# Scores of two heads in one matmul by zero-padded queries, opening constants asked for earlier, and a new order of steps on every engine

## The chip, the cores and the metric

The kernel runs on the 8 cores of one Trainium2 chip. Each core takes 2048 of the 16384 prompt tokens, the 512 tokens ahead of them (the halo, whose keys, values and convolution inputs its first tokens need), and one of the eight sample streams of 16 tokens. The cores share no results during the run. The metric is the device time in microseconds (us) of the slowest core. Engines: PE is TensorE (matmul), ACT ScalarE, DVE VectorE, POOL GpSimd and SP SyncE; the last two mostly issue DMA transfers.

## What is computed

One layer of a streaming encoder with three residual parts, each normalised before and after (D_MODEL 1024, 8 heads of 64, FFN 4096):

```python
q, k, v, ga, gb = split(rms_norm(x, g_mix_pre) @ w_in)       # 1024 -> 5 x 512
u = ga * sigmoid(gb)
a = band_attn(q, k, v, table)          # chunks of 64, each sees itself and 8 chunks before
c = silu(group_layer_norm(depthwise_conv(u_ext, w_dw) + b_dw))   # causal, width 31
x = x + rms_norm(concat(rms_norm(a, g_attn), rms_norm(c, g_conv)) @ w_out, g_mix_post)
x = x + rms_norm(mem_attn(rms_norm(x, g_mem_pre), mk, mv) , g_mem_post)   # 4 heads of 256, 256 memory tokens
x = x + rms_norm(square(relu(rms_norm(x, g_ffn_pre) @ w_up)) @ w_down, g_ffn_post)
```

Inside the band attention, for each head h and query, s = q_h . k_h / 8 + table_h[distance], p = softmax(s), o = p @ v_h. The outputs are the new x of prompt and samples, and the rolling key, value and convolution buffers.

## The kernel before

A core's tokens are worked off in groups: four of 512 (g = 0 to 3, four tiles of 128 each), the sample stream (SAMPLE = 4, 16 rows) together with group 0, and the halo (HALO = -1), of which only k, v, ga and gb are made. The program is a list of named steps with keys, such as `("q", g, oc)` or `("S", g, pi, hg, jt)`; a step has a part on each engine that takes part in it. The steps lie in four streams: 0 the main line, 1 the convolution, 2 the writing of results, 3 the FILL stream, which holds the memory keys and values and then the FFN, one group behind the main line. The table TURNS says for PE, ACT, DVE and SP how many steps it takes of which stream in turn. So every engine has a fixed order and executes in it; a step that isn't ready holds up all that stand behind it on its engine. Engines wait for each other by semaphores only.

The steps that the change and the prediction speak of:

- `na`, `nt`: norm of a tile on ACT, transposition on PE (L836) into the one bank PT, and the scaled copy on DVE (L1352), which frees PT. Third key 0 is the mixer's norm, 2 the FFN's (whose target is hnB).
- `gb`, `ga`, `q`, `k`, `v`, `kt`, `vt`: the projection through w_in, weights as moving or stationary side (L773, L779). k4, q4 and so on below are those of the sample stream, k-1 and v-1 those of the halo.
- `more`, `ebd`: loads of small constants by SP, among them `anti` into tC, from which DVE makes `jb` (L1323); the table of the bias (tabp, two tiles `ebd` 3 and 4) comes by SP and is split on DVE (L1334, L1339, L1341).
- `usp`: u is staged and sent back by SP in 16 DMAs to the tile U, with channels on partitions (L1656); `cv` are the 16 groups of 9 shift matmuls on U (L930), for group 0 once the U of the group and of the halo is there; `cvo`, `cpA` to `cpD`, `cpT` are the tail of the convolution: normalisation and activation of a tile on DVE and ACT, and its transposition on PE (L947).
- `S`: scores of one key tile jt for four heads (hg) of one query tile pi (L891); `PV`: probabilities times values (L908); `AN`: norm of the attention's output, transposed on PE (L917).
- `wo1`, `wo2`: the output projections of mixer and memory attention (L779); `up`, `dn`: the FFN (L773 and L1017).
- Weights come in blocks of 1 MB into a ring of 5 slots (s_ring), loaded by POOL (L1725) in the order in which PE uses them first; a load waits for the last reader of the block that had its slot. Other loads are issued by SP, or by POOL ahead of the ring's later blocks (`caches`).

The scores before, four matmuls of 64 rows and 128 columns per step, and PV's head order that goes with it:

```python
for h in range(hg, 8, 2):
    hp, base, first = h // 2, (h % 2) * 64, pos(h) % 4 * 128
    m = mm(out[0:kr, first:first + nq], lhsT=kb[base:base + 64, hp, slot, 0:kr],
           rhs=qT(g)[base:base + 64, hp, pi * 128:pi * 128 + nq], start=True, stop=True)
```

PSUM: PA has four banks (in two pairs), PB three, PT one; a step that takes a bank waits until what was in it has been read.

## Time and profile before

| what | value |
|---|---|
| time, median of 3 runs (lowest to highest) | 1414.77 us (1413.86 to 1414.77) |
| time of the profiled execution | 1409.19 us |
| its span in the trace (slowest core) | 1407.7 us |
| spans of the 8 cores | 1389.6 to 1407.7 us |
| PE busy | 1119.6 us, 80% |
| ACT busy | 773.4 us, 55% |
| DVE busy | 575.8 us, 41% |
| POOL busy | 105.8 us, 8% |

The span is the time from the first to the last instruction of the core that took longest; the time of the execution is 1.5 us more. The runs that are compared were not profiled, and their median is 5.6 us, or 0.4%, above the profiled execution. Busy shares are means over the whole span; the rows further down go by stretches.

### The profile page before, as it was taken

Reading aid. Unit: us, or ns where it says so; the run is one execution under the profiler, and the core shown is the slowest. Engines: PE = TensorE matmul, PEld = TensorE weight load, DVE = VectorE, ACT = ScalarE, POOL = GpSimd, SP = SyncE. Lnnn points to the kernel's source line nnn. Section 1 sums busy time; section 2 is a strip of 40 time slices with the busy share of each in tenths; the row PEclk is TensorE's granted clock in tenths of the full one; section 3 lists DMA queues with packets and bytes.
Section 4 is the critical chain, followed back from the end, with each engine's and each line's share of the span. In section 5 each row is a group of like instructions: output and inputs, shape, how many; then the busy total and the mean of one; then the engine's idle time right before and its main releaser. Section 6 shows DMA issues by size and latency. Waiting matters only on the chain.

```text
span 1407.7 us, 21115 instructions; the slowest of 8 cores (1389.6 to 1407.7 us)
## 1 busy us (share of the span) xinstructions
PE 1119.6 (80%) x6977; PEld 561.7 (40%) x7088; DVE 575.8 (41%) x811; ACT 773.4 (55%) x1608; POOL 105.8 (8%) x126
## 2 busy tenths in 40 slices
...
GB/s 197 166 96 105 105 71 53 34 135 56 137 202 110 4 85 164 112 91 119 174 198 64 168 121 111 144 155 184 194 224 129 60 94 135 157 173 219 155 157 94
DMA packets 153546, 181.27 MB, mean 129 GB/s; under 512 B 20610, under 2 KB 138288, under 8 KB 153408
## 3 DMA queue, kind: packets, MB, share of 16 engines
...
## 4 chain that ended last, share of the span: by engine, by line
PE 53%; ACT 16%; DMA 12%; issue 9%; DVE 6%; SPq 4%; ACTq 1%; DVEq 0%; POOLq 0%
PE p_PB L1017 13%; PE p_PB L773 11%; PE p_PA L773 10%; PE p_PA L779 7%; DMA s_ring<-wdn 3%; PE p_PA L891 3%; SPq L1656 3%; PE p_PA L930 3%; ACT s_junk L1069 2%; DMA s_U<-s_UV 2%; ACT s_junk L1249 2%; DMA s_ring<-w_in 2%; PE p_PA L908 2%; DMA s_xs<-tabp 1%; PE p_PT L836 1%
## 5 line engine op out<-in xcount | busy, mean ns | idle before, releaser
L773 PE MATMUL p_PB<-s_hnB,s_ring 128*128 128x512 bf16 (+1 forms) x1055 | 250.2, 390 | 24.4 <-DMA s_ring<-wup 8.6
L1017 PE MATMUL p_PB<-s_ring,s_hid 128*128 128x512 bf16 x996 | 238.6, 394 | 16.4 <-DMA s_ring<-wdn 6.1
L773 PE MATMUL p_PA<-s_UV,s_ring 128*128 128x512 bf16 x751 | 175.2, 394 | 8.6 <-DMA s_ring<-w_in 5.5
L773 PEld LDWEIGHTS p_PB<-s_hnB,s_ring 128*128 128x128 bf16 x1088 | 106.8, 101 | 149.4 <-issue 45.2
L1283 ACT ACTIVATE s_tCB<-p_PB 128x512 f32<-128x512 f32 (+1 forms) x160 | 81.9, 512 | 146.6 <-PE p_PB L773 141.2
L1566 DVE TENSOR_TENSOR s_acc<-s_acc,p_PB 128x512 f32<-128x512 f32 x96 | 64.9, 684 | 230.0 <-PE p_PB L1017 230.0
L1017 PEld LDWEIGHTS p_PB<-s_ring,s_hid 128*128 128x128 bf16 x1024 | 101.3, 101 | 141.0 <-issue 34.3
L779 PE MATMUL p_PA<-s_ring,s_mixT 128*128 128x512 bf16 x498 | 119.8, 395 | 6.2 <-DVE s_mixT L1527 2.1
L773 PEld LDWEIGHTS p_PA<-s_UV,s_ring 128*128 128x128 bf16 x768 | 76.8, 101 | 104.4 <-issue 21.7
L1441 DVE TENSOR_TENSOR s_slab<-s_same,s_wph 128x1152 bf16<-128x1152 bf16 x64 | 84.8, 1351 | 41.4 <-PE p_PA L930 41.3
L836 PE MATMUL p_PT<-s_idb,s_xnb 128*128 128x128 bf16 (+1 forms) x456 | 38.5, 233 | 73.1 <-ACT s_xnb L1076 35.0
L1164 ACT ACTIVATE s_P<-p_PA 128x512 bf16<-128x512 f32 x128 | 73.2, 594 | 37.3 <-PE p_PA L891 35.3
L1285 ACT ACTIVATE s_hid<-s_tCB 128x512 bf16<-128x512 f32 x128 | 80.6, 629 | 11.8
L1535 DVE SCALAR_TENSOR_TENSOR p_PA<-p_PA,s_st_p,s_gbc 128x1024 f32<-128x1024 f32 (+1 forms) x34 | 43.9, 1292 | 93.8 <-ACT s_st_p L1040 93.8
L779 PEld LDWEIGHTS p_PA<-s_ring,s_mixT 128*128 128x128 bf16 x512 | 51.2, 102 | 70.0 <-issue 19.0
L891 PE MATMUL p_PA<-s_UV,s_KR 64*128 64x128 bf16 x640 | 64.6, 247 | 11.0 <-ACT s_P L1164 7.9
L1352 DVE TENSOR_TENSOR s_UV<-p_PT,s_gfm 128x1024 bf16<-128x1024 bf16 x32 | 39.0, 1220 | 79.2 <-PE p_PT L836 79.2
L1249 ACT ACTIVATE s_junk<-p_PA 128x1024 bf16<-128x1024 f32 (+1 forms) x34 | 34.6, 1018 | 60.3 <-PE p_PA L779 60.2
L836 PEld LDWEIGHTS p_PT<-s_idb,s_xnb 128*128 128x128 bf16 (+1 forms) x456 | 29.9, 105 | 93.4 <-issue 91.2
L930 PE MATMUL p_PA<-s_slab,s_U 128*128 128x128 bf16 x576 | 45.7, 236 | 26.6 <-DMA s_U<-s_sbf 15.7
L891 PEld LDWEIGHTS p_PA<-s_UV,s_KR 64*128 64x128 bf16 x640 | 42.8, 107 | 37.3 <-issue 34.7
L1725 POOL DMA_DIRECT2D s_ring<-wdn x32 | 28.1, 877 | 345.6 <-PE p_PB L1017 210.1
...
## 6 DMA issues: line engine op xcount, KB each, us to landing
s_ring<-wup POOLq DMA_DIRECT2D x32, 1024.0 KB, 20.4
s_ring<-wdn POOLq DMA_DIRECT2D x32, 1024.0 KB, 17.2
s_ring<-w_in POOLq DMA_DIRECT2D x20, 1024.0 KB, 23.2
...
s_ring<-w_out POOLq DMA_DIRECT2D x8, 1024.0 KB, 10.9
s_ring<-wq POOLq DMA_DIRECT2D x8, 1024.0 KB, 11.9
s_ring<-wo POOLq DMA_DIRECT2D x8, 1024.0 KB, 11.6
...
```

The lines of the kernel that those rows point to most:

```text
L773: m = mm(out[:, 0:n], lhsT=w[:, kc, oc * 128:(oc + 1) * 128], rhs=src[:, kc, c0:c0 + n], start=(kc == 0), stop=(kc == 7))
L779: m = mm(out[0:r, half * 512:(half + 1) * 512], lhsT=src[:, kc, c0:c0 + r], rhs=w[:, kc, :], start=(kc == 0), stop=(kc == 7))
L836: m = transpose(out[:, kc, 0:r], x[0:r, kc * 128:(kc + 1) * 128], idb[0:r, 0:r])
L891: m = mm(out[0:kr, first:first + nq], lhsT=kb[base:base + 64, hp, slot, 0:kr], rhs=qT(g)[base:base + 64, hp, pi * 128:pi * 128 + nq], star ...
L930: m = mm(PA.of["cv", g, oc][:, first:first + 128], lhsT=U[:, cg, d:d + 128], rhs=w[:, d, :], start=(d == 0), stop=(d == NSHIFT - 1))
L1017: m = mm(out[0:r, :], lhsT=hidden(g)[:, (8 * c + kc) % 12, ti * 128:ti * 128 + r], rhs=w[:, kc, :], start=(kc == 0), stop=(kc == 7))
L1164: activation(out=to[0:kr, :, :], in_=src[0:kr, :, 0:nq], func=AF.Exp, scale=0.125).then_inc(*up("S", g, pi, hg, jt))
L1249: activation(out=junk[0:r, :], in_=src[0:r, :], func=AF.Square, accum_out=stat[0:r, 0:1]).then_inc(*up("pna", g, ti, w, i=0))
L1283: activation(out=tCB[:, 0:n], in_=PB.of["up", g, c, j][:, 0:n], func=AF.Relu).then_inc(*up("relu", g, c, j))
L1285: activation(out=hidden(g)[:, (c % 3) * 4 + j, 0:n], in_=tCB[:, 0:n], func=AF.Square).then_inc(*up("hid", g, c, j))
L1441: tt(out=slab[n % 2][:].rearrange("p d (o c) -> p (d o) c", o=4), in0=same[:].unsqueeze(1).to_broadcast([128, 4 * NSHIFT, 32]), in1=wph[:, ...
L1566: tt(out=a, in0=a, in1=PB.of["dn", g, c, half, ti][0:r, :], op=ALU.add).then_inc(*up("acc", g, c, half, ti))
```

## The change

1. Scores: qT holds each pair of heads twice, once with the second head's 64 rows set to zero and once with the first head's. ACT writes the one copy (scale `head[:, 0:1]`, ones above, zeros below), DVE the other (a new step part `q`, scale `head[:, 1:2]`), and the PSUM bank is free once DVE is done (`qo`). A score step is then two matmuls of 128 rows and 256 columns. Heads stand in their plain order in the probabilities, the output and the table of the bias.
2. u is staged in mixT instead of the spare half of UV. DVE's `ga` of group g waits for the last `wo2` of group g-1; the load of the cached keys (also to mixT) moves on POOL behind all 16 `usp` DMAs of group 0.
3. Opening: `anti`, `valid`, `far`, `gac` and both tiles of the bias table are loaded by SP ahead of `usp` of group 0; bdwb, lng, lnb behind it. DVE's copy of `jb` stands in a step of its own, `jbc`, in front of `ebd` 3.
4. DVE's `nt` of the FFN's norm in groups 1 to 3 waits for the last `up` of the group before.
5. TURNS is new for all four engines.

```diff
-    steps += own[:9] + [("more",)] + own[9:13] + [("na", SAMPLE, 0, 0)] + own[13:17] + [("nt", SAMPLE, 0, 0)]
-
-    steps += [("na", HALO, 0, 0)] + own[17:21] + [("ebd", 3), ("na", HALO, 1, 0)] + own[21:23] + [("nt", HALO, 0, 0)]
+    steps += own[:8] + [("more",), ("ebl", 3), ("ebl", 4)] + own[8:13] + [("rows",)] + [("na", SAMPLE, 0, 0)] + own[13:17] + [("nt", SAMPLE, 0, 0)]
+
+    steps += [("na", HALO, 0, 0)] + own[17:21] + [("jbc",), ("ebd", 3), ("na", HALO, 1, 0)] + own[21:23] + [("nt", HALO, 0, 0)]
...
 TURNS = {
-    "PE": [(0, 89), (1, 1), (0, 10), (1, 1), (0, 14), (1, 2), (0, 1), (3, 1), (0, 1), (3, 1), (0, 1), (1, 3), (0, 1),
+    "PE": [(0, 113), (1, 2), (0, 4), (1, 2), (0, 1), (3, 1), (0, 1), (3, 1), (0, 1), (1, 3), (0, 1), (3, 1), (0, 1),
...
-        ustage = lambda g: uH if g == HALO else UV[1 - g % 2][:, 4:8, :].rearrange("p o (i a) -> p o i a", i=4)
+        ustage = lambda g: uH if g == HALO else mixT[:, 4:8, :].rearrange("p o (i a) -> p o i a", i=4)
...
-                out = PA.take(pe, sig, ("q", g, oc), (("q", g, oc), 0), among=3)
+                out = PA.take(pe, sig, ("q", g, oc), (("qo", g, oc), 0), among=3)
...
-                pe.wait_ge(*at("q", g, 3))
+                pe.wait_ge(*at("qo", g, 3))
...
-                for h in range(hg, 8, 2):
-                    hp, base, first = h // 2, (h % 2) * 64, pos(h) % 4 * 128
-                    m = mm(out[0:kr, first:first + nq], lhsT=kb[base:base + 64, hp, slot, 0:kr],
-                           rhs=qT(g)[base:base + 64, hp, pi * 128:pi * 128 + nq], start=True, stop=True)
+                out = out.rearrange("p (h q) -> p h q", h=4)
+                for hp in (2 * hg, 2 * hg + 1):
+
+                    first = hp % 2 * 2
+                    m = mm(out[0:kr, first:first + 2, 0:nq], lhsT=kb[:, hp, slot, 0:kr],
+                           rhs=qT(g)[:, 2 * hp:2 * hp + 2, pi * 128:pi * 128 + nq], start=True, stop=True)
...
-                activation(out=qT(g)[:, oc, 0:n], in_=PA.of["q", g, oc][:, 0:n], func=AF.Copy).then_inc(*up("q", g, oc))
+                activation(out=qT(g)[:, 2 * oc, 0:n], in_=PA.of["q", g, oc][:, 0:n], func=AF.Identity,
+                           scale=head[:, 0:1]).then_inc(*up("q", g, oc))
...
+                if w == 2 and g in (1, 2, 3):
+
+                    dve.wait_ge(*at("up_ps", g - 1, 7, 3))
...
+                    if g >= 1:
+                        dve.wait_ge(*at("wo2_ps", g - 1, 3))
...
+            def q(g, oc):
+                n = GROUPS[g].n
+                dve.wait_ge(*at("q", g, oc))
+                ts(out=qT(g)[:, 2 * oc + 1, 0:n], in0=PA.of["q", g, oc][:, 0:n], scalar1=head[:, 1:2], scalar2=None,
+                   op0=ALU.mult).then_inc(*up("qo", g, oc))
...
             def more():
-                load(out=gac[:], in_=gac_d).then_inc(*up("d_more", i=0))
...
                 load(out=tC[:, 0:128], in_=anti_d).then_inc(*up("d_jb"))
+                load(out=valid[:], in_=valid_d).then_inc(*up("d_more", i=0))
+                load(out=far[:], in_=far_d.partition_broadcast(128)).then_inc(*up("d_more", i=1))
+                load(out=gac[:], in_=gac_d).then_inc(*up("d_more", i=2))
...
+                pool.wait_ge(*at("d_u", 0, i=15))
+                load(out=ckb, in_=ck.rearrange("(t p) c -> p t c", p=128)).then_inc(*up("d_ck", i=2))
                 pool.wait_ge(*at("vrs"))
```

Three places in the new order, as rows of one engine's program (line, operation, target and source, shape, how many).

The first is the opening. On DVE, behind the copies of u of group 0 (L1389 before, L1416 after, four of them), `jb` is the cast from s_tC, and the scaled copy to s_W1s is the `nt` of the sample stream. Before:

```order
L1389 TENSOR_TENSOR s_UV<-p_PA,s_P 128x512 x4
L1323 CAST s_sbf<-s_tC 128x128
L1352 TENSOR_TENSOR s_W1s<-p_PT,s_gfm 128x128
L1364 CAST s_VR<-s_valid 128x8 x2
L1334 TENSOR_TENSOR s_xs<-s_xs,s_far 128x1024
```

After:

```order
L1416 TENSOR_TENSOR s_mixT<-p_PA,s_P 128x512 x4
L1422 TENSOR_SCALAR s_UV<-p_PA,s_head 128x512 x4
L1376 TENSOR_TENSOR s_W1s<-p_PT,s_gfm 128x128
L1389 CAST s_VR<-s_valid 128x8 x2
L1344 CAST s_sbf<-s_tC 128x128
L1355 TENSOR_TENSOR s_xs<-s_xs,s_far 128x1024
```

The cast from s_tC moved from in front of the sample's `nt` to behind it and behind two of the copies of `valid`; the second copies of q stand in front of them all.

On PE, a little later, the first `cv` (s_slab,s_U) and what stands around it: q of the samples (s_W1s,s_ring 128x16), the second norm of the memory tokens (s_idb,s_xnb, the second of the two), k-1 and v-1 (s_hid, 128x512), k4, v4 and kt4 (s_W1s). Before:

```order
L773 MATMUL p_PA<-s_W1s,s_ring 128x16 x16
L930 MATMUL p_PA<-s_slab,s_U 128x128 x9
L773 MATMUL p_PA<-s_W1s,s_ring 128x16 x16
L836 MATMUL p_PT<-s_idb,s_xnb 128x128 x8
L773 MATMUL p_PA<-s_hid,s_ring 128x512 x32
L773 MATMUL p_PA<-s_W1s,s_ring 128x16 x16
L930 MATMUL p_PA<-s_slab,s_U 128x128 x9
L773 MATMUL p_PA<-s_W1s,s_ring 128x16 x16
L779 MATMUL p_PA<-s_ring,s_W1s 16x512 x8
L779 MATMUL p_PA<-s_ring,s_hid 128x512 x32
```

After:

```order
L787 MATMUL p_PA<-s_W1s,s_ring 128x16 x32
L850 MATMUL p_PT<-s_idb,s_xnb 128x128 x8
L787 MATMUL p_PA<-s_hid,s_ring 128x512 x32
L787 MATMUL p_PA<-s_W1s,s_ring 128x16 x32
L793 MATMUL p_PA<-s_ring,s_W1s 16x512 x8
L793 MATMUL p_PA<-s_ring,s_hid 128x512 x32
L946 MATMUL p_PA<-s_slab,s_U 128x128 x18
```

Three steps of q4 or k4, one memory norm and the projections k-1, kt4 and v-1 stand in front of the first `cv` instead of behind it.

The second place is the end of the attention of group 0 on PE: S (s_KR), PV (s_VR,s_P), AN (s_sba), the transposed tail of the convolution (s_idb,s_sbf) and wo1 (s_ring,s_mixT). Before:

```order
L891 MATMUL p_PA<-s_UV,s_KR 128x128 x12
L908 MATMUL p_PA<-s_VR,s_P 128x65 x40
L917 MATMUL p_PT<-s_idb,s_sba 128x128 x4
L947 MATMUL p_PA<-s_idb,s_sbf 128x128 x8
L779 MATMUL p_PA<-s_ring,s_mixT 128x512 x16
L947 MATMUL p_PA<-s_idb,s_sbf 128x16 x4
```

After:

```order
L907 MATMUL p_PA<-s_UV,s_KR 128x256 x10
L924 MATMUL p_PA<-s_VR,s_P 128x65 x40
L963 MATMUL p_PA<-s_idb,s_sbf 128x128 x8
L933 MATMUL p_PT<-s_idb,s_sba 128x128 x4
L793 MATMUL p_PA<-s_ring,s_mixT 128x512 x16
L963 MATMUL p_PA<-s_idb,s_sbf 128x16 x4
```

The last two transpositions of the convolution moved in front of the last AN; on DVE and ACT the tail of the last two tiles, of which they are made, begins with the first score steps of the last query tile instead of with the second ones.

The third place is the end of group 3 on PE: wo2 (s_ring,s_mixT), up (s_hnB) and dn (s_hid) of group 2, and the transpositions of the FFN's norm (s_idb,s_xnb). Before:

```order
L779 MATMUL p_PA<-s_ring,s_mixT 128x512 x16
L1017 MATMUL p_PB<-s_ring,s_hid 128x512 x8
L773 MATMUL p_PB<-s_hnB,s_ring 128x512 x64
L1017 MATMUL p_PB<-s_ring,s_hid 128x512 x64
L773 MATMUL p_PB<-s_hnB,s_ring 128x512 x32
L836 MATMUL p_PT<-s_idb,s_xnb 128x128 x8
L779 MATMUL p_PA<-s_ring,s_mixT 128x512 x16
L836 MATMUL p_PT<-s_idb,s_xnb 128x128 x8
```

After:

```order
L793 MATMUL p_PA<-s_ring,s_mixT 128x512 x16
L850 MATMUL p_PT<-s_idb,s_xnb 128x128 x8
L787 MATMUL p_PB<-s_hnB,s_ring 128x512 x8
L793 MATMUL p_PA<-s_ring,s_mixT 128x512 x16
L787 MATMUL p_PB<-s_hnB,s_ring 128x512 x56
L1033 MATMUL p_PB<-s_ring,s_hid 128x512 x64
L787 MATMUL p_PB<-s_hnB,s_ring 128x512 x32
L1033 MATMUL p_PB<-s_ring,s_hid 128x512 x24
```

The last of the four tiles of wo2, after which the two ring slots of its weights are free, moved from behind to in front of 56 + 64 + 32 matmuls of the FFN of group 2.

## Rows read from the trace of the kernel before

**Rows 1.** From the page: engines, the chain that ended last, two of its groups.

```profile
PE 1119.6 (80%) x6977; PEld 561.7 (40%) x7088; DVE 575.8 (41%) x811; ACT 773.4 (55%) x1608; POOL 105.8 (8%) x126
...
PE 53%; ACT 16%; DMA 12%; issue 9%; DVE 6%; SPq 4%; ACTq 1%; DVEq 0%; POOLq 0%
...
L1566 DVE TENSOR_TENSOR s_acc<-s_acc,p_PB 128x512 f32<-128x512 f32 x96 | 64.9, 684 | 230.0 <-PE p_PB L1017 230.0
...
L891 PEld LDWEIGHTS p_PA<-s_UV,s_KR 64*128 64x128 bf16 x640 | 42.8, 107 | 37.3 <-issue 34.7
```

**Rows 2.** Busy time by stretches, last columns granted PE clock, DMA share, GB/s.

```profile
84.00:119.00 35.00, 10.63 (x178) 8.01 (x178) 6.70 (x18) 11.61 (x37) 5.11 (x7) 0.50 1.09 138
...
152.00:242.00 90.00, 56.75 (x595) 37.55 (x598) 57.58 (x114) 60.81 (x142) 3.51 (x4) 0.70 0.40 71
...
368.00:500.00 132.00, 106.03 (x856) 59.59 (x870) 64.40 (x109) 83.42 (x185) 7.01 (x8) 0.81 0.70 118
...
1237.00:1316.00 79.00, 60.08 (x267) 26.13 (x270) 21.87 (x22) 33.51 (x63) 7.89 (x9) 0.89 1.08 192
```

**Rows 3.** PE's waits from 53 to 120 us: total, times, longest.

```profile
PE p_PA L930 <- DMA s_U<-s_sbf: 15.7, 1, 15.7
PE p_PT L836 <- DVE s_W1s L1352: 9.3, 1, 9.3
```

**Rows 4.** PE's timeline of the opening: start, length, line, idle time before in brackets.

```profile
53.53 5.35 PE L779 MATMUL p_PA<-s_ring,s_UV 128*128 128x512 bf16 x24
...
68.22 1.01 PE L836 MATMUL p_PT<-s_idb,s_xnb 128*128 128x128 bf16 x8 [9.33 <-DVE s_W1s L1352]
...
83.58 1.01 PE L773 MATMUL p_PA<-s_hid,s_ring 128*128 128x32 bf16 x32 [4.15 <-DVE s_hid L1352]
...
100.34 0.62 PE L773 MATMUL p_PA<-s_W1s,s_ring 128*128 128x16 bf16 x16
116.66 1.12 PE L930 MATMUL p_PA<-s_slab,s_U 128*128 128x128 bf16 x9 [15.70 <-DMA s_U<-s_sbf]
...
138.70 0.62 PE L836 MATMUL p_PT<-s_idb,s_xnb 128*128 128x128 bf16 x8
```

**Rows 5.** DVE's timeline, the same columns.

```profile
67.65 0.23 DVE L1323 CAST s_sbf<-s_tC 128x128 bf16<-128x128 f32 x1 [26.90 <-DMA s_tC<-anti]
```

**Rows 6.** SP's queue, the same columns: 16 DMAs of the halo's U.

```profile
95.10 12.35 SPq L1656 DMA_DIRECT2D s_U<-s_sbf  x16
```

**Rows 7.** DMA queues from 40 to 53 us: packets, MB, share of 16 engines.

```profile
q0 software_dynamic: 2108, 1.99, 103.1%
q1 hardware_dynamic: 1176, 0.29, 17.0%
```

**Rows 8.** DMA issued from 5.6 to 6.0 us: KB each, us to landing.

```profile
s_ring<-w_in POOLq DMA_DIRECT2D x1, 1024.0 KB, 46.6
```

**Rows 9.** PE's timeline, end of the attention of group 0.

```profile
228.10 0.58 PE L917 MATMUL p_PT<-s_idb,s_sba 128*128 128x128 bf16 x4 [3.74 <-ACT s_sba L1177]
237.08 0.58 PE L947 MATMUL p_PA<-s_idb,s_sbf 128*128 128x128 bf16 x4 [8.40 <-ACT s_sbf L1233]
...
241.93 5.79 PE L779 MATMUL p_PA<-s_ring,s_mixT 128*128 128x512 bf16 x15 [2.14 <-DVE s_mixT L1527]
```

**Rows 10.** PE's waits from 960 to 1040 us.

```profile
PE p_PA L773 <- DMA s_ring<-w_in: 5.5, 1, 5.5
```

**Rows 11.** PE's waits from 1236 to 1320 us.

```profile
PE p_PB L773 <- DMA s_ring<-wup: 8.6, 2, 7.5
PE p_PB L1017 <- DMA s_ring<-wdn: 6.1, 1, 6.1
```

**Rows 12.** POOL's queue near 1241 us: two blocks of wup.

```profile
1241.37 1.75 POOL L1725 DMA_DIRECT2D s_ring<-wup  x2 [3.01 <-PE p_PA L779]
```

**Rows 13.** PE's timeline: score matmuls, and matmuls of 128 rows and 256 columns.

```profile
143.08 1.04 PE L773 MATMUL p_PB<-s_hnB,s_ring 128*128 128x256 bf16 x8
...
151.69 0.62 PE L891 MATMUL p_PA<-s_UV,s_KR 64*128 64x128 bf16 x8
```

More of the change, by code:

```diff
@@ L46 @@
     "wdl": {"d_wdl": 2},
-    "more": {"d_more": 6, "d_jb": 1, "jb": 1},
+    "more": {"d_more": 3, "d_jb": 1},
+    "jbc": {"jb": 1},
+    "rows": {"d_rows": 3},
     "vrs": {"vrs": 1},
-    "ebd": {"d_eb": 1, "eb_hi": 3},
+    "ebl": {"d_eb": 1},
+    "ebd": {"eb_hi": 3},
     "eb": {"eb_ps": 1, "eb": 1},
@@ L67 @@
     "gl": {"d_gain": 1},
-    "q": {"q_ps": 1, "q": 1},
+    "q": {"q_ps": 1, "q": 1, "qo": 1},
     "k": {"k_ps": 1, "k": 1},
@@ L316 @@
 TURNS = {
[24 rows of a table removed]
-    "ACT": [(0, 114), (3, 1), (0, 1), (3, 1), (0, 2), (3, 1), (0, 1), (3, 1), (0, 1), (3, 1), (0, 5), (3, 1), (0, 3),
[16 rows of a table removed]
-    "DVE": [(0, 54), (1, 1), (0, 2), (1, 1), (0, 30), (1, 1), (0, 7), (1, 1), (0, 20), (1, 10), (0, 11), (1, 1),
[17 rows of a table removed]
[27 rows of a table added]
+    "ACT": [(0, 119), (3, 1), (0, 3), (3, 3), (0, 3), (3, 1), (0, 6), (3, 1), (0, 1), (3, 1), (0, 2), (3, 1), (0, 8),
[20 rows of a table added]
+    "DVE": [(0, 56), (1, 1), (0, 34), (1, 1), (0, 22), (1, 2), (0, 5), (1, 10), (0, 12), (1, 3), (0, 6), (1, 1),
[19 rows of a table added]
 }
@@ L470, in named @@
             return name + "_last"
+        if name == "d_u" and key[0] == HALO:
+            return name + "_halo"
         if name in PER_STAGING:
@@ L1316, in const, with jbc @@
                 nc.vector.memset(probs(0)[0:64, 0, :, 64:128], 0.0).then_inc(dve0, 1)
+                for e in range(2):
+                    nc.vector.memset(head[0:64, e:e + 1], 1.0 - e).then_inc(dve0, 1)
+                    nc.vector.memset(head[64:128, e:e + 1], e).then_inc(dve0, 1)
                 dve.wait_ge(*at("d_const", i=1))
                 copy(out=idb[:], in_=idf[:]).then_inc(*up("const"))
-            def more():
-                dve.wait_ge(*at("d_more", i=5))
+            def jbc():
+                dve.wait_ge(*at("d_more", i=2))
                 dve.wait_ge(*at("d_jb"))
@@ L1566, in dn @@
                 tt(out=a, in0=a, in1=PB.of["dn", g, c, half, ti][0:r, :], op=ALU.add).then_inc(*up("acc", g, c, half, ti))
-            part = {"const": const, "more": more, "vrs": vrs, "ebd": ebd, "ebm": ebm, "nt": nt, "mvt": mvt, "v1": v1, "vt": vt, "ush": ush,
-                    "ga": ga, "u32": u32_, "S": S, "PV": PV, "AN": AN, "cv": cv, "cvo": cvo, "cvs": cvs, "cpA": cpA, "cpB": cpB, "cpC": cpC,
+            part = {"const": const, "jbc": jbc, "vrs": vrs, "ebd": ebd, "ebm": ebm, "nt": nt, "mvt": mvt, "v1": v1, "vt": vt, "ush": ush,
+                    "q": q, "ga": ga, "u32": u32_, "S": S, "PV": PV, "AN": AN, "cv": cv, "cvo": cvo, "cvs": cvs, "cpA": cpA, "cpB": cpB, "cpC": cpC,
                     "cpT": cpT, "pn": pn, "mO": mO, "dn": dn}
```

31 lines of the change are left out of this document (15 added, 16 removed), and 121 rows, old and new, of the table TURNS.

## The prediction

> **What bounds the kernel now.** I read the page first. PE is busy for 80% of the span, no other engine above 55%, and the chain of work that ended last is PE for 53%, with ACT at 16%, DMA at 12% and DVE at 6% [rows 1]. So a change gains where it takes idle time of PE away, 20% of 1407.7 us or 288 us. The busy time by stretches says where that lies [rows 2]: PE is busy for 10.6 of 35 us from 84 to 119, for 56.8 of 90 us in the attention of group 0, for 106 of 132 us in group 1's first part, and for 60 of 79 us near 1237, where the DMA share is 1.08, that is, full. The waits of PE and its timeline then name what ended the idle time in each place; the terms below are taken from these.
>
> **Opening.** Two long waits stand there [rows 3]. PE waits 9.3 us for the bank PT, because DVE's copy to s_W1s comes late. DVE itself sat idle for 26.9 us before the cast of `anti` [rows 5]; SP had issued that load behind the 16 DMAs of `usp`. The reader is to see that two rows of two engines tell one story: the late load, not DVE, holds PE. In the new order the load is asked for ahead of `usp` and the cast stands behind the s_W1s copy, so the copy can follow PE's transposition. The v block ends at 53.53 + 5.35 = 58.9 [rows 4]; the transposition that started at 68.22 can start at about 59. All that follows moves with it, so gb of the halo starts at 83.58 - 9.3 = 74.3.
>
> The second wait is 15.7 us for the halo's U, at the first `cv`. From the first of the 16 DMAs at 95.10 [rows 6] to the start of `cv` at 116.66 [rows 4] lie 21.6 us, and PE had run out of work at 100.34 + 0.62 = 101.0. Now k-1, kt4, v-1, q4, k4 and one norm stand in front of `cv`. Their length is read between two rows: from the first `cv` at 116.66 to the second memory norm at 138.70 lie 22.0 us, of which two groups of 9 shift matmuls take 1.1 + 0.7 and the moved work the other 20 [rows 4]. With both shifted by 9.3, PE runs out at 91.7 + 20 = 111.7, and U lands at 107.4. The wait has gone whole, with 4 us to spare. Both waits give 25.0 us. I take off 1 us for the four new copies of q on DVE, 4 x 0.684 = 2.7 us by the nearest DVE row (128x512 from PSUM, [rows 1]), most of which lie under the v block's matmuls. **-24 us**; bounds -9 (only the first wait goes) and -29 (the smaller waits between the halo's norms, 4.15 us before gb [rows 4], go too).
>
> What moved on the queues: `usp` now stands behind four small loads and two tables on SP. What it delays is U of group 0, which no one needs before `cv` at about 110; nothing. POOL now stops at `usp` of group 0 and holds all later ring blocks behind it; the first of these waits in any case until the sample's gb has been read, after the halo's gb that starts at 74 by the sum above, and U of group 0 is asked for from about 45. Nothing, and if that cover went, the memory weights would come late by the same amount.
>
> **End of the attention of group 0.** PE waits 3.74 us for AN, then 8.40 for the convolution's tail and 2.14 before wo1 starts at 241.93 [rows 9]. AN's transposition ended at 228.68, so 13.3 us pass in which PE only waits for tiles 2 and 3 of the convolution. The new order starts their tail one half query tile earlier, and the transpositions stand before AN. The tail's work on ACT and DVE isn't less, it moves to where PE waits for scores; there DVE is busy 57.6 and ACT 60.8 of 90 us [rows 2], a third is free. If all fits, wo1 starts behind AN and its copy at about 230, -12. **-10 us**, as some of the moved work will delay the scores; bounds -14 and 0.
>
> **Groups 1 to 3.** In group 3's projection PE waits 5.5 us for w_in [rows 10]; the new order puts FFN steps there and asks for these blocks earlier. **-4**. The many small waits of groups 1 and 2 are reshuffled, in a stretch with 26 of 132 us idle [rows 2]; no row says how. I take 0, between -20 (most of one such stretch) and +15 (below, the ring).
>
> **End.** PE waits 8.6 us for wup and 6.1 for wdn [rows 11]. The two blocks of wup are issued together at 1241.37, right after PE's wo2 released POOL [rows 12]. The last wo2 tile now stands 152 FFN matmuls earlier, 152 x 0.22 = 33 us by the 5.35 us for 24 [rows 4]. The loads are asked for earlier by up to that, but the DMA engines are full already (1.08, 192 GB/s, [rows 2]) and 2 MB need 11 us of them at that rate, so not all of 14.7 comes back. **-10**; bounds 0 and -15.
>
> **Scores, q and the added waits.** Eight score matmuls of 64 rows and 128 columns came in 0.62 us, eight matmuls of 128 rows and 256 columns in 1.04 us [rows 13]. A score step of four took half of the first, 0.31; of two it takes a quarter of the second, 0.26. For 160 steps of the groups and 10 of the sample stream that is -8 us at most, and where PE waits for ACT's exponentials it is nothing. **0**, bounds -8 and +3. The Trainium skill, page "TensorE: Matmul & The Clock Gate", section "Part 3: Packing small matmuls", says that a weight load overlaps matmuls in flight only when it goes to other rows of the array. By it, full-height scores would show their loads; the row of 1.04 us for eight full-height matmuls leaves no room for eight loads of 0.1 us beside eight times 256 columns, so the trace speaks against it. It is a rival below.
>
> The other q copies on DVE, 12 x 0.684 = 8 us, lie in projections where DVE waits for PE; ACT's scaled copy is a copy of the same shape. Nothing; if DVE were late there, the three q banks would hold PE by 0.7 us a step. DVE's `nt` of the FFN norm now waits for the last `up` of the group before. Behind it on DVE stand the residual of the last wo2 tile and the next `nt`; the last `up` stands on PE in front of the next transposition anyway, and the dn additions that it needs are in front of it on DVE. 0. `ga` waits for wo2 of the group before, long past. 0.
>
> **Sum.** -24 - 10 - 4 - 10 = -48 against the profiled execution's 1409.2, so 1361. The median of the runs is 0.4% above the profiled one, so 1366 is expected of a median.
>
> **Rivals.**
> 1. The opening's loads collide. From 40 to 53 us the ring's queue alone takes 103% of the engines and SP's 17% [rows 7], and the v block, asked for by 6.0, took 46.6 us [rows 8], so it landed near 52 for a start at 53.5: about 1.5 us of slack. The tables that SP now asks for before 40 us take their share from k and v. If v lands 10 us late, the first gain is gone, and the moved projections cannot help it: -14 instead of -24, 1376. For it: the full queues; against: the tables are asked for in any case. The Trainium skill, "DMA: Bandwidth & Descriptors", section "Queues, rings and completion order", says that an engine takes packets from its queue rows in turn; by that, SP's late loads would get a full share, and this rival's case would hold.
> 2. The ring gives it back. What PE gains earlier it loses waiting for weights that the DMA can't bring sooner: end and groups 1 to 3 give 0, or +10, with the opening and the attention's end still gained: 1375 to 1390. For it: a DMA share of 1.08 near the end [rows 2].
> 3. Slower. In the new order the blocks of k and v in groups 1 to 3 take slots that gb or ga free, later than before. From gb's end PE has ga, q and k ahead of v, three blocks of 32 matmuls or 7.1 us each (5.35 / 24 x 32, [rows 4]), 21 us. A block that lands as slowly as the first v did, 46.6 us [rows 8], comes 25 us late. In three groups that is +75, more than the 48 gained: 1440. It decides from 16 us late per group on; against it, the DMA share of 0.70 near 368 us leaves the engines 30% free [rows 2].
> 4. The score matmuls show their weight loads: two of 107 ns by the score loads' row [rows 1] in each of 170 steps, +36: 1402 at the worst.
> 5. The groups' new order gives as much as the opening: -20 more, 1346.
>
> **Chances.** The forecast 50%, rival 1 15%, rival 2 12%, rival 3 6%, rival 4 5%, rival 5 12%. By itself the forecast reaches from 1356 to 1376. To hold 8 in 10, the range runs from 1342 to 1394, with rivals 1, 2 and 5 inside and 3 and 4 out. A difference of 0.2%, 2.8 us, is about what a measurement of this kernel can tell from no change. Faster by more 0.90, within it 0.03 (rival 2 or 3 in part), slower 0.07.
>
> **What would show it.** In the trace after: PE's first halo transposition near 59 without a wait for s_W1s; the first `cv` near 112 without a wait for U, and the second memory norm near 114; wo1 of group 0 some 34 us earlier than 241.9, directly behind AN; no wait for w_in in group 3, and shorter waits for wup and wdn at the end; eight full-height score matmuls of 256 columns in about 1.0 us. I am wrong if k and v of the opening show waits of 5 us and more, if w_in or wup appear as releasers in the groups' projections, or if score steps grow to 0.4 us and more.

## The result, and the profile after

The changed kernel takes 1312.24 us in the median of 4 runs (1308.85 to 1421.28); the kernel before, on the same chip, 1414.77 (1413.86 to 1415.82). The ratio is 0.9267, with a 95% interval of 0.9241 to 0.9293. (In the run of 1421.28 one die ran at a lower clock throughout; such runs stand in some medians here and in none of the ratios, and two cores that ran so for a whole stage of a profile are left out of the means over its cores.) The profiled execution, one of the four, took 1314.28, its span is 1313.2 us. Forecast were 1366 and at best 1342: the sign was right, the size wrong by half, -102.5 us against -48.

The page after, engines and the chain that ended last, as in [rows 1], the score matmuls' group (count, busy us and mean ns, idle before and its releasers), and the loads of wup (KB each, median us to landing):

```profile
PE 1090.2 (83%) x6748; PEld 538.9 (41%) x6748; DVE 585.3 (45%) x835; ACT 770.9 (59%) x1608; POOL 105.6 (8%) x126
...
PE 52%; ACT 17%; DMA 15%; issue 9%; DVE 6%; ACTq 1%; another core or an unknown queue 0%; POOL 0%; DVEq 0%; POOLq 0%; SPq 0%
...
L907 PE MATMUL p_PA<-s_UV,s_KR 128*128 128x256 bf16 x320 | 64.6, 302 | 24.8 <-ACT s_P L1181 8.7
...
s_ring<-wup POOLq DMA_DIRECT2D x32, 1024.0 KB, 19.5
```

The score matmuls' group on the page before:

```profile
L891 PE MATMUL p_PA<-s_UV,s_KR 64*128 64x128 bf16 x640 | 64.6, 247 | 11.0 <-ACT s_P L1164 7.9
```

PE's busy time fell from 1119.6 to 1090.2 us, its idle time from 288 to 223; the score matmuls themselves are busy for as long as before, 64.6 us. The page does not say where the rest was gained. For that the program is cut at points that both kernels have, on every core: the first score matmul of each group (S0 to S3), the first wo2 matmul of group 3, and the end. At these points both have done the same share of the FFN behind the main line, but for two of 256 steps at S1 and one at S2 (a step is 8 matmuls of 0.22 us). Idle time is the part of a stage in which no matmul of PE runs; time at half clock is that of the trace's records with a granted clock of 1.2 GHz in place of 2.4. Means over the 8 cores, worked out from the two traces:

| stage | before: us, idle, half clock | after: us, idle, half clock | change |
|---|---|---|---|
| start to S0 | 148.6, 59.4, 52.5 | 128.5, 40.4, 28.6 | -20.1 |
| S0 to S1 | 254.0, 76.3, 102.8 | 242.8, 65.3, 83.9 | -11.2 |
| S1 to S2 | 310.2, 42.2, 56.7 | 284.0, 36.1, 37.3 | -26.2 |
| S2 to S3 | 318.9, 47.6, 61.9 | 277.2, 26.2, 12.1 | -41.7 |
| S3 to wo2 of group 3 | 152.8, 18.4, 23.0 | 148.4, 17.8, 13.5 | -4.4 |
| to the end | 214.7, 31.2, 21.1 | 217.9, 32.3, 26.2 | +3.2 |
| sum | 1399.2, 275.1, 318.0 | 1298.8, 218.1, 201.6 | -100.4 |

Two things are to be seen. First the place: 68 of the 100 us lie between S1 and S3, where I had put 0 and 4. Second the kind: only 57 us are idle time; the other 43 are time in which PE was running, and ran faster. The time in which it ran while the half clock was granted fell from 194 to 127 us. If a matmul takes twice as long there, as the two levels suggest, half of these 67 us, about 33 of the 43, is what the clock gave back: an estimate from these rows.

The same on one core each, by stretches (columns as in [rows 2]: length, busy time of PE, PEld, DVE, ACT and POOL, granted clock, DMA share, GB/s). Before: S1 to S2, S2 to S3, and the end from the first wo2 of group 3.

```profile
405.30:717.10 311.80, 267.85 (x1749) 133.80 (x1778) 122.37 (x170) 178.03 (x390) 22.78 (x26) 0.90 0.70 117
717.10:1035.20 318.10, 270.75 (x1558) 135.14 (x1582) 144.85 (x196) 179.91 (x358) 24.53 (x28) 0.90 0.87 150
1187.00:1407.70 220.70, 184.57 (x833) 82.33 (x847) 62.98 (x71) 88.68 (x164) 18.40 (x21) 0.94 0.91 157
```

After, the same three:

```profile
371.00:658.60 287.60, 250.13 (x1675) 126.35 (x1673) 124.05 (x173) 176.46 (x389) 21.86 (x25) 0.93 0.78 126
658.60:941.10 282.50, 253.84 (x1523) 124.36 (x1521) 146.95 (x205) 180.52 (x362) 25.35 (x29) 0.96 0.94 160
1089.00:1313.20 224.20, 188.04 (x849) 82.69 (x847) 62.98 (x71) 88.29 (x164) 18.36 (x21) 0.93 0.89 154
```

In S2 to S3 DVE and ACT do as much as before; PE is busy for 17 us less at a clock of 0.96 in place of 0.90 and idle for 19 us less.

**Opening.** PE's timeline after, for [rows 4]:

```profile
46.79 7.07 PE L787 MATMUL p_PA<-s_UV,s_ring 128*128 128x512 bf16 x32 [1.34 <-DMA s_ring<-w_in]
...
56.05 7.03 PE L793 MATMUL p_PA<-s_ring,s_UV 128*128 128x512 bf16 x24 [1.91 <-DMA s_ring<-w_in]
62.92 0.61 PE L850 MATMUL p_PT<-s_idb,s_xnb 128*128 128x128 bf16 x8
...
76.12 1.01 PE L787 MATMUL p_PA<-s_hid,s_ring 128*128 128x32 bf16 x32 [2.82 <-DVE s_hid L1376]
...
106.11 7.08 PE L793 MATMUL p_PA<-s_ring,s_hid 128*128 128x512 bf16 x32
113.03 1.17 PE L946 MATMUL p_PA<-s_slab,s_U 128*128 128x128 bf16 x18
...
115.95 0.62 PE L850 MATMUL p_PT<-s_idb,s_xnb 128*128 128x128 bf16 x8
```

Both long waits of [rows 3] have gone. The first halo transposition starts at 62.92 in place of 68.22, behind the v block without a wait; that block itself came 2.5 us later and ran longer. The first `cv` starts at 113.03 in place of 116.66, now with the moved projections in front of it, and the second memory norm at 115.95 in place of 138.70.

**End of the attention of group 0**, for [rows 9]:

```profile
198.05 1.26 PE L924 MATMUL p_PA<-s_VR,s_P 128*128 128x65 bf16 x20 [3.13 <-DVE s_a L1459]
200.53 0.59 PE L963 MATMUL p_PA<-s_idb,s_sbf 128*128 128x128 bf16 x4 [1.23 <-ACT s_sbf L1250]
202.67 0.58 PE L963 MATMUL p_PA<-s_idb,s_sbf 128*128 128x128 bf16 x4 [1.55 <-DVE s_mixT L1560]
205.26 0.59 PE L933 MATMUL p_PT<-s_idb,s_sba 128*128 128x128 bf16 x4 [2.01 <-ACT s_sba L1194]
205.81 4.42 PE L793 MATMUL p_PA<-s_ring,s_mixT 128*128 128x512 bf16 x10
```

The waits of 3.74, 8.40 and 2.14 us have become 1.23, 1.55 and 2.01, while the wait in front of the last PV has grown from 1.35 to 3.13; wo1 stands directly behind AN, 36 us earlier than before.

**Groups 1 and 2.** PE's waits from S1 to S2 before (total us, times, longest):

```profile
PE p_PB L773 <- ACT s_tCB L1283: 15.6, 17, 2.6
```

and after:

```profile
PE p_PA L963 <- ACT s_sbf L1250: 10.8, 1, 10.8
...
PE p_PB L787 <- ACT s_tCB L1300: 3.3, 5, 1.0
```

Before, `up` steps of the FFN stood close together, and many waited for ACT to read one of the three banks PB: 17 short waits, 15.6 us. After, there are 5. In their place the convolution's tail is now waited for once, 10.8 us.

**End.** PE's waits after, for [rows 11]:

```profile
PE p_PB L787 <- DMA s_ring<-wup: 9.2, 2, 5.7
PE p_PB L1033 <- DMA s_ring<-wdn: 6.8, 2, 4.0
PE p_PB L1033 <- ACT s_hid L1302: 3.4, 2, 1.7
```

Those of [rows 11] are 9.2 and 6.8 in place of 8.6 and 6.1. Nothing was gained. In the stretch in which they lie the DMA engines are full, share 1.06:

```profile
1160.00:1230.00 70.00, 52.08 (x200) 21.02 (x199) 10.63 (x10) 28.84 (x52) 5.88 (x7) 0.85 1.06 192
```

### The profile page after: what moved, and what is told of

The parts are those of the page before. It is cut to its first block, busy times and chain, and to the rows that moved or that the text cites. A ratio compares the mean times of both kernels' runs of the same rounds, so it can differ in the third digit from the quotient of the medians.

```text
span 1313.2 us, 20595 instructions; the slowest of 8 cores (1290.8 to 1313.2 us)
## 1 busy us (share of the span) xinstructions
PE 1090.2 (83%) x6748; PEld 538.9 (41%) x6748; DVE 585.3 (45%) x835; ACT 770.9 (59%) x1608; POOL 105.6 (8%) x126
## 4 chain that ended last, share of the span: by engine, by line
PE 52%; ACT 17%; DMA 15%; issue 9%; DVE 6%; ACTq 1%; another core or an unknown queue 0%; POOL 0%; DVEq 0%; POOLq 0%; SPq 0%
PE p_PB L1033 13%; PE p_PB L787 12%; PE p_PA L787 10%; PE p_PA L793 9%; DMA s_ring<-wdn 6%; DMA s_ring<-wup 4%; DMA s_ring<-w_in 3%; PE p_PA L907 2%; ACT s_P L1181 2%; ACT s_junk L1085 2%; ACT s_junk L1266 2%; PE p_PA L946 1%; PE p_PT L850 1%; ACT s_tCB L1300 1%; ACT s_xnb L1092 1%
## 5 line engine op out<-in xcount | busy, mean ns | idle before, releaser
L1033 PEld LDWEIGHTS p_PB<-s_ring,s_hid 128*128 128x128 bf16 x1024 | 101.1, 100 | 140.9 <-issue 32.3
L787 PEld LDWEIGHTS p_PA<-s_UV,s_ring 128*128 128x128 bf16 x768 | 76.1, 100 | 97.5 <-issue 12.8
L907 PE MATMUL p_PA<-s_UV,s_KR 128*128 128x256 bf16 x320 | 64.6, 302 | 24.8 <-ACT s_P L1181 8.7
L1181 ACT ACTIVATE s_P<-p_PA 128x512 bf16<-128x512 f32 x128 | 73.7, 594 | 15.1 <-PE p_PA L907 12.1
L793 PEld LDWEIGHTS p_PA<-s_ring,s_mixT 128*128 128x128 bf16 x512 | 50.5, 101 | 68.2 <-issue 15.4
L1760 POOL DMA_DIRECT2D s_ring<-wup x32 | 28.0, 875 | 312.0 <-PE p_PB L787 91.4
L1085 ACT ACTIVATE s_junk<-s_xt 128x1024 bf16<-128x1024 f32 x36 | 37.6, 1045 | 14.9 <-DVE s_xt L1580 14.6
## 6 DMA issues: line engine op xcount, KB each, us to landing
s_ring<-wup POOLq DMA_DIRECT2D x32, 1024.0 KB, 19.5
```

The costliest lines, as they stand in the source:

```text
L787: m = mm(out[:, 0:n], lhsT=w[:, kc, oc * 128:(oc + 1) * 128], rhs=src[:, kc, c0:c0 + n], start=(kc == 0), stop=(kc == 7))
L793: m = mm(out[0:r, half * 512:(half + 1) * 512], lhsT=src[:, kc, c0:c0 + r], rhs=w[:, kc, :], start=(kc == 0), stop=(kc == 7))
L907: m = mm(out[0:kr, first:first + 2, 0:nq], lhsT=kb[:, hp, slot, 0:kr], rhs=qT(g)[:, 2 * hp:2 * hp + 2, pi * 128:pi * 128 + nq], start=True ...
L1033: m = mm(out[0:r, :], lhsT=hidden(g)[:, (8 * c + kc) % 12, ti * 128:ti * 128 + r], rhs=w[:, kc, :], start=(kc == 0), stop=(kc == 7))
L1085: activation(out=junk[0:r, :], in_=src[0:r, :], func=AF.Square, accum_out=st_n[0:r, 0:1]).then_inc(*up("na", g, ti, w, i=0))
L1181: activation(out=to[0:kr, :, :], in_=src[0:kr, :, 0:nq], func=AF.Exp, scale=0.125).then_inc(*up("S", g, pi, hg, jt))
```

## The experiments

Two theories stood against each other. A: the new order of the groups removes many short waits and fills the attentions, and PE, with fewer gaps, is granted the full clock for longer. B: the new form of the scores does it, the order little. All kernels are edits of the changed one unless said otherwise; every ratio is to the kernel before on the same chip. A profiled sum, where given, is the mean over the cores as in the table; that of the changed kernel is 1298.8.

### The old scores on the new order, twice

```diff
-                for hp in (2 * hg, 2 * hg + 1):
...
-                    m = mm(out[0:kr, first:first + 2, 0:nq], lhsT=kb[:, hp, slot, 0:kr],
-                           rhs=qT(g)[:, 2 * hp:2 * hp + 2, ...], ...)
+                for h in range(hg, 8, 2):
...
+                    m = mm(out[0:kr, first:first + nq], lhsT=kb[base:base + 64, hp, slot, 0:kr],
+                           rhs=qT(g)[base:base + 64, hp, ...], ...)
```

With it go the second copies of q on DVE and the plain order of heads.

> The changed kernel with the scores, q copies and head order of before (four matmuls of 64 rows and 128 columns per step, one copy of q), all else as changed. Theory A (the new order of steps in groups 1 and 2 gives what the prediction missed): no difference from the changed kernel, 1308 to 1318. Theory B (full-height scores of 256 columns keep PE busier and so its clock up): 25 to 60 us slower, 1337 to 1372.

Measured: 1325.52 us, 0.9318 (0.9257 to 0.9379). The time lies between the two ranges, 8 us above that of A. Without the new scores 6.8 of the 7.3 per cent are still there: B falls as the main cause. What the form gives is too small to be read off two chips, so both kernels ran once more on one.

> The changed kernel itself, on the same chip as the next one, as its reference: 0.924 to 0.930 of before.

> The changed kernel with the scores, q copies and head order of before, timed beside it on one chip to size the form's share. By the profiles of the two kernels, 14 to 18 us slower, 1.010 to 1.014 of the changed kernel, all of it while score steps run. If the earlier difference was between chips: within 0.3% of it.

Measured: 1316.04 with the new form, 0.9275 (0.9231 to 0.9318); 1317.13 with the old, 0.9335 (0.9312 to 0.9358). The ratios differ by 0.6% or 8.5 us, and their intervals only just meet; expected was twice as much. The profiled sums are 1296.1 and 1311.0, all of the difference between the first scores and the end (3.5, 4.8, 4.2 and 1.9 us in the stages from S0). One attention of group 1 on core 0, the new form, then the old:

```profile
370.30:429.20 58.90, 43.97 (x509) 30.53 (x512) 44.13 (x76) 48.66 (x113) 2.18 (x3) 0.86 0.66 113
```

```profile
372.60:435.60 63.00, 48.67 (x587) 33.11 (x591) 44.12 (x76) 48.68 (x113) 1.76 (x2) 0.84 0.58 99
```

DVE and ACT do the same in both; PE takes 4 us longer. So the form is worth 8 to 15 us.

Stages worked out from the traces as in the table also say what each part takes away. With the old scores PE is idle for 213.0 us and runs for 1098.0, where the kernel before has 275.1 and 1124.1; it runs for 138 us at half clock in place of 194. So the change without the form takes 62 us of idle time and 26 of running time, and half of the 56 us fewer at half clock, 28, accounts for these 26 (the estimate from above). The form takes no idle time: with it PE is idle for 218.4 us, but runs for 20 us less, and at half clock for 121 us in place of 138.

### Four full-height matmuls of 128 columns

```diff
-                for hp in (2 * hg, 2 * hg + 1):
+                for hl in range(4):
+                    h = 4 * hg + hl
...
-                           rhs=qT(g)[:, 2 * hp:2 * hp + 2, pi * 128:pi * 128 + nq], ...)
+                           rhs=qT(g)[:, h, pi * 128:pi * 128 + nq], ...)
```

> The changed kernel with score steps of four full-height matmuls of 128 columns, one head each, by the same zero-padded queries. If the number of matmuls and weight loads costs what the old form cost more (about 10 to 16 us over the kernel): all of it is lost, 1322 to 1330. If the array's rows in use do (the clock): nothing is lost, 1308 to 1316.

Measured: 1307.24, 0.9248 (0.9173 to 0.9322), profiled sum 1296.4. The same attention on core 0:

```profile
376.60:435.10 58.50, 42.44 (x588) 31.90 (x590) 43.98 (x76) 48.29 (x113) 1.75 (x2) 0.88 0.60 104
```

As many matmuls as the old form, and as short as the new. So "one matmul for two heads" is not what the form gains, and 640 full-height weight loads in place of 320 cost nothing that shows. The second case of the expectation came true, in which nothing is lost. The Trainium skill, page "TensorE: Matmul & The Clock Gate", section "Part 3: Packing small matmuls", lets a load overlap matmuls in flight only when it goes to other rows. The trace does not agree: all score loads of this kernel go to all 128 rows, and twice as many of them made the stretch no longer.

### The form alone, on the order of before

From the kernel before, with the new scores, q and staging of u; the loads of the opening keep their places, and `jb` follows `more` at once:

```diff
-    steps += own[:9] + [("more",)] + own[9:13] + ...
+    steps += own[:9] + [("more",), ("rows",), ("jbc",)] + own[9:13] + ...
```

> The order and the loads of before, with the changed kernel's scores, q copies, staging of u and waits. Theory A with the form as a smaller term: 10 to 18 us faster than before, all in the four attentions, 1397 to 1406. Theory B: 50 us or more faster. If the new copies and waits cost something by themselves: no faster than before.

Measured: 1421.97, 0.9995 (0.9945 to 1.0045). No gain in the time. In the profile the attentions are shorter, by 5.1, 2.3, 9.1 and 2.6 us, and from S0 to the end the kernel takes 1236.1 us in place of 1250.6; but the opening takes 160.3 in place of 148.6. DVE's timeline on core 0 says why:

```profile
60.03 0.52 DVE L1336 CAST s_sbf<-s_tC 128x128 bf16<-128x128 f32 x1 [19.23 <-DMA s_gac<-gac]
60.17 2.06 DVE L1414 TENSOR_SCALAR s_UV<-p_PA,s_head 128x512 bf16<-128x512 f32 x3
```

and PE's waits up to 160 us:

```profile
PE p_PA L779 <- DVE s_UV L1414: 16.3, 1, 16.3
PE p_PA L938 <- DMA s_U<-s_sbf: 15.4, 1, 15.4
```

The second copies of q stand on DVE behind the cast, which waits for the late loads, and now PE waits for them, 16.3 us. With the cast in front of these copies, the new form needs the earlier loads. And the 14.5 us behind S0 are about what the form gives by itself, so the new place of u and the added waits, which this kernel has too, cost next to nothing.

### The order of before from group 1 on

TURNS of the change up to S1, that of before behind it, on all four engines; on PE, for instance, at the end of group 3:

```diff
-MATMUL p_PA<-s_ring,s_mixT 128x512 x16
-MATMUL p_PT<-s_idb,s_xnb 128x128 x8
-MATMUL p_PB<-s_hnB,s_ring 128x512 x8
-MATMUL p_PA<-s_ring,s_mixT 128x512 x16
...
+MATMUL p_PA<-s_ring,s_mixT 128x512 x16
+MATMUL p_PB<-s_ring,s_hid 128x512 x8
+MATMUL p_PB<-s_hnB,s_ring 128x512 x64
...
```

> The changed kernel with its order up to the first score step of group 1, and from there the order of before on all four engines. Theory A: only the gain up to there (34 to 37 us) is left, so 1370 to 1385. Theory B: most stays, 1312 to 1335, with at most the -9 us of group 3's projection lost.

Measured: 1367.06, a little below theory A's range, 0.9613 (0.9535 to 0.9692), profiled sum 1360.0. Against the changed kernel 3.5% are gone, 49 us (61 in the profiles). 0.9613 of 1414.77 is 1360, near the 1366 that I had forecast: I had priced the change without its groups. That the two are so near is in part luck, for the 10 us of the end stand in the forecast and not in this kernel, and the gain of the form the other way round.

### The order of before in one group

Group 2 alone (S2 to S3) has the order of before; in its attention on PE, for instance:

```diff
-MATMUL p_PB<-s_hnB,s_ring 128x512 x24
-MATMUL p_PA<-s_UV,s_KR 128x256 x4
-MATMUL p_PA<-s_slab,s_U 128x128 x9
-MATMUL p_PA<-s_UV,s_KR 128x256 x2
-MATMUL p_PA<-s_VR,s_P 128x65 x20
-MATMUL p_PB<-s_hnB,s_ring 128x512 x48
+MATMUL p_PB<-s_hnB,s_ring 128x512 x8
+MATMUL p_PA<-s_UV,s_KR 128x256 x6
+MATMUL p_PA<-s_VR,s_P 128x65 x20
+MATMUL p_PB<-s_hnB,s_ring 128x512 x16
```

> The changed kernel with the order of before on all four engines between the first score step of group 2 and that of group 3 alone (the writing of results included). Theory A (the new order gives the missed gain): 30 to 42 us of the stretch's gain are lost, 1340 to 1356, most of it between the first score step and the projection behind the attention. Theory B (the score matmuls' form gives it): within 5 us of the changed kernel.

Measured: 1337.84, 0.9474 (0.9425 to 0.9522); S2 to S3 takes 306.4 us in place of 277.2, 49.5 of them idle in place of 26.2. The loss of 29 us is just under what theory A says, but it lies behind the attention: that is no longer than in the changed kernel, with fewer FFN steps in it (its row stands further down).

Group 1 alone (S1 to S2); the attention on PE now begins so:

```diff
-MATMUL p_PA<-s_UV,s_KR 128x256 x4
-MATMUL p_PA<-s_slab,s_U 128x128 x9
-MATMUL p_PA<-s_UV,s_KR 128x256 x4
-MATMUL p_PA<-s_slab,s_U 128x128 x9
...
+MATMUL p_PA<-s_UV,s_KR 128x256 x2
+MATMUL p_PA<-s_slab,s_U 128x128 x9
+MATMUL p_PA<-s_UV,s_KR 128x256 x6
+MATMUL p_PA<-s_slab,s_U 128x128 x18
...
```

> The changed kernel with the order of before on all four engines between the first score step of group 1 and that of group 2 alone. If the new order gives what the stretch gained behind its attention: 10 to 18 us slower, in memory attention and in the FFN steps behind it, with PE waiting for ACT's evacuation of up again. If the stretch's gain came from the attention's scores: under 4 us slower.

Measured: 1342.01, 0.9396 (0.9301 to 0.9491); S1 to S2 takes 305.4 in place of 284.0. PE's waits from 360 to 690 us, core 0:

```profile
PE p_PB L783 <- ACT s_tCB L1296: 15.7, 16, 2.8
PE p_PA L942 <- DMA s_U<-s_mixT: 9.2, 2, 6.1
```

The 15.6 us of short waits for ACT are back with their number. By the profiled sums, 1321.5 and 1325.5, group 1's order is worth 23 us and group 2's 27; timed, 18 and 29. Together that is 47 to 50 us, most of the 49 to 61 that were lost with the old order from S1 on, group 3 included.

The old order of group 2 on PE alone, with the new one on ACT, DVE and SP, cannot run: the engines would wait for one another without end. The same holds for group 2's old order on all engines if the writing of results stays in its new place. So the engines' shares in these gains are not separated.

### Eight `up` steps out of the attention of group 2

Only the FFN's place in that one attention is changed:

```diff
-MATMUL p_PB<-s_hnB,s_ring 128x512 x24
+MATMUL p_PB<-s_hnB,s_ring 128x512 x8
...
-MATMUL p_PA<-s_VR,s_P 128x65 x20
-MATMUL p_PB<-s_hnB,s_ring 128x512 x48
-MATMUL p_PA<-s_VR,s_P 128x65 x20
-MATMUL p_PB<-s_hnB,s_ring 128x512 x8
+MATMUL p_PA<-s_VR,s_P 128x65 x40
+MATMUL p_PB<-s_hnB,s_ring 128x512 x72
```

> The changed kernel with eight FFN steps (64 matmuls, 13.8 us at full clock) moved out of the attention of group 2 to right behind its last PV; nothing else is moved. If it is these FFN steps beside the scores that take the idle time: 8 to 17 us lost in that attention and little gained behind it. If the order of the convolution or of ACT and DVE does it: under 4 us lost.

Measured: 1317.28, 0.9318 (0.9273 to 0.9363), profiled sum 1309.3, of it S2 to S3 290.7 in place of 277.2. The profiles' 10.5 us agree with the ratio's 0.5%, whose interval reaches to nothing. The clear evidence is the attention of group 2 itself, on core 0. Before:

```profile
711.40:782.60 71.20, 55.53 (x549) 37.18 (x549) 46.73 (x66) 41.43 (x90) 2.62 (x3) 0.78 0.64 133
```

After:

```profile
653.20:715.00 61.80, 55.55 (x528) 32.39 (x526) 55.61 (x88) 51.40 (x110) 4.38 (x5) 1.00 0.86 168
```

With eight steps moved behind it:

```profile
654.10:715.60 61.50, 43.73 (x457) 27.29 (x459) 55.03 (x87) 45.19 (x99) 2.62 (x3) 0.92 0.76 160
```

With the old order of group 2:

```profile
653.60:711.80 58.20, 42.68 (x455) 28.30 (x458) 46.45 (x66) 40.94 (x89) 2.62 (x3) 0.94 0.74 149
```

The attention takes 61.8 us with the eight steps and 61.5 without: some 70 matmuls ran in time in which PE otherwise waits. Without them this wait, which the changed kernel doesn't have there, stands in the attention:

```profile
PE p_PA L923 <- DVE s_a L1458: 8.9, 1, 8.9
```

With the steps its clock is at 1.00, without them at 0.92. That is theory A in one pair of rows. I had expected the loss in the attention. It shows behind it, where the moved steps now take time of their own: S2 to S3 is 13.5 us longer.

The first and the last row don't show the form by itself, because what goes ahead of them differs too: with the old order in group 1 as well, this attention takes 67.3 us with the new scores. Summed up from S0 to the end, the form takes 14.5 us off the order of before (1236.1 in place of 1250.6) and 14.8 off the new one (1168.3 in place of 1183.1). The gains of form and order add up.

### The opening, one wait at a time

The first two `cv` steps back to their old places on PE, nothing else; the first of them:

```diff
-MATMUL p_PA<-s_W1s,s_ring 128x16 x32
+MATMUL p_PA<-s_W1s,s_ring 128x16 x16
+MATMUL p_PA<-s_slab,s_U 128x128 x9
+MATMUL p_PA<-s_W1s,s_ring 128x16 x16
```

> The changed kernel with PE's first two cv steps at the places that they had before (between the projections of the sample's q, ahead of the second memory norm, k-1 and v-1); loads as changed. If the moved projections fill the wait for the halo's U, as the prediction says: PE waits 12 to 16 us for U again and the kernel is 10 to 16 us slower, 1321 to 1330. If U now comes early enough by itself: under 4 us.

Measured: 1319.12, 0.9261 (0.9197 to 0.9325). In the profile the opening is 11.2 us longer, and the wait is back:

```profile
PE p_PA L946 <- DMA s_U<-s_sbf: 13.3, 1, 13.3
```

The loads back behind `usp` on SP:

```diff
-    steps += own[:8] + [("more",), ("ebl", 3), ("ebl", 4)] + own[8:13] + [("rows",)] + ...
+    steps += own[:9] + [("more",), ("rows",)] + own[9:13] + ...
```

> The changed kernel with the small constants and both tables of the bias asked for where they were before (behind the DMAs of U of group 0, the second table right ahead of its use); the order of PE, ACT and DVE as changed. If these loads hold DVE up as before: 6 to 11 us slower, 1318 to 1324, with k and v of the own tokens landing 2 to 4 us earlier. If the moved cast alone was enough: no slower, or up to 3 us faster by the earlier k and v.

Measured: 1312.49, 0.9236 (0.9162 to 0.9309). In the profile the opening is 6.7 us longer, and the wait for PT's reader stands there again:

```profile
PE p_PT L850 <- DVE s_hid L1376: 14.8, 3, 11.9
```

With the loads put back, the w_in blocks of k and v land 0.2 and 0.35 us later than in the kernel before, in place of 1.9 and 4.0 (means over the cores): it is the earlier loads that delay them.

In the times neither of the two is seen: the intervals reach 0.6 and 0.7%, up to 10 us, to either side. By the profiled sums over the same cores the first kernel is 11 us longer than the changed one, the second 1 us: what the late loads cost in the opening is gained back behind it. So the late loads' cost is shown for the opening alone and not for the total.

### Half of the weights at the end

In group 3's FFN only the first half of each block of wup and wdn is loaded; the rest of the slot holds old values, so the output is another one.

```diff
+                    k = 4 if g == 3 and w[:2] in ("up", "dn") else 8
-                    load(out=ring[n][:], in_=block_source(w)).then_inc(ring_sem[n], 16)
+                    load(out=ring[n][:, 0:k], in_=block_source(w)[:, 0:k]).then_inc(ring_sem[n], 16)
```

> The changed kernel, loading only the first half of each block of FFN weights of group 3 (16 blocks, half the bytes), so the last group's FFN computes with what lay in the other half of the slots. If the DMA engines' rate sets the waits for wup and wdn at the end: these waits of 16 us go, 10 to 16 us faster. If the time at which the slots come free sets them: under 4 us faster.

Measured: 1283.76, 0.9035 (0.8979 to 0.9090). The last stage takes 197.6 us in place of 217.9, with 18.8 idle in place of 32.3; that is more than the 16 us of waits, and PE's time at half clock in this stage fell too, from 26.2 to 10.8 us. Its waits and its stretch:

```profile
PE p_PB L1033 <- ACT s_hid L1302: 3.4, 2, 1.7
PE p_PB L1033 <- ACT s_tCB L1300: 0.8, 1, 0.8
```

```profile
1065.00:1275.00 210.00, 195.06 (x923) 88.15 (x921) 70.41 (x84) 96.03 (x178) 17.09 (x22) 0.98 0.73 132
```

No wait for weights is left, and the clock is at 0.98. The loads are asked for at the same places in the program; what held the end was the time that the bytes take.

## Why the prediction was wrong in size, point by point

- **Opening, -24: right.** -20.1 by the table. Both waits went by the mechanism named; the three steps' starts were given as 59, 74.3 and 112 and came at 62.92, 76.12 and 113.03. The 3 to 4 us missing are rival 1 in small: k landed 1.9 us later than before and v 4.0 (means over the cores), and PE waited 1.3 and 1.9 us for them. The Trainium skill, page "DMA: Bandwidth & Descriptors", section "Queues, rings and completion order", has engines take packets from their queue rows in turn; the delay agrees with it in sign. The rival's 10 us were far too much.
- **End of the attention of group 0, -10: right.** -10.7 from the last PV to wo1, and some 4 more up to the queries of the memory.
- **Groups 1 to 3, -4: the step that failed.** Of the new order of groups 1 and 2 I wrote "no row says how", and put it at 0, between -20 and +15. Here the change took 72 us by the table, and 62 of them are there with the old scores too (stages of 288.2, 281.2 and 150.7 us). The bound of -20 came from one stretch of 132 us and its 26 idle us, while from S1 to S3 alone there were 90 us idle and 119 at half clock. A row gave a sign of it: from 368 to 500 us a granted clock of 0.81 stands in [rows 2] beside the idle time, and I read only the idle time. Putting one group's order back costs 23 us (group 1) and 27 us (group 2) in the profiles: in group 1 the short waits for ACT come back, in group 2 FFN steps no longer run in the attention's gaps.
- **Scores, q and the added waits, 0: mis-sized.** 8 to 15 us less, where I allowed -8. The reason given, shorter steps of fewer matmuls, is not it: twice as many matmuls of full height take no longer. Rival 4, visible weight loads, is wrong for the same reason.
- **End, -10: wrong.** +3.2. The last wo2 does stand earlier (10.4 us behind the first in place of 50.2), but its two slots went to the next blocks in the ring's order, `dn` and `up` of group 2. On the slowest cores the first three `up` blocks of group 3 were asked for 40.1, 47.0 and 53.9 us behind the first wo2 in place of 50.5, 54.4 and 55.3, the first `dn` at 63.1 in place of 62.9. But the three `up` blocks landed only 0 to 5 us sooner, 63.5, 79.5 and 92.2 us behind it in place of 63.4, 82.8 and 97.5. The result lies beyond my bound of 0, and the experiment with half of the bytes shows that the rate is what is short.
- **Rivals.** 2 was right for the end only (its 1375 is counted from the profiled execution, from the median it would be 1380). 3, k and v late, did not happen: behind the opening PE shows no wait for w_in. 5 came true in direction, and more than three times its size.

What stays open: why matmuls of 64 rows make the stretch longer. On the pages of the two kernels that ran on one chip the score matmuls take 64.5 us in the new form and 65.3 in the old, so their own busy time hardly differs. The clock does: PE runs for 121 us at half clock with the new form, 119 with four full-height matmuls, and 138 with the old form. By the estimate from above, half of the 17 us is what that costs, 9 of the 15; the rest is not explained, and why the clock falls with the old form isn't shown. The old form also leaves out the second copies of q and has another order of heads; these were not tried apart.
